# A two-layer decoder on eight cores: the first transfers and casts in another order, and eight up blocks shared by the first two groups

**Profiler page.** How to read it: one execution, slowest core, us unless ns; L and a number is a source line. 1 busy time by engine, 2 the same in 40 slices (tenths; PEclk the granted TensorE clock), 3 DMA queues, 4 the chain that set the end, 5 groups by cost and what they waited for, 6 DMA issues and landing times.

```text
span 3168.3 us, 47747 instructions; the slowest of 8 cores (3162.6 to 3168.3 us)
## 1 busy us (share of the span) xinstructions
PE 3070.1 (97%) x15968; PEld 1428.2 (45%) x15968; DVE 1500.1 (47%) x2395; ACT 1554.8 (49%) x2803; POOL 853.8 (27%) x519
## 2 busy tenths in 40 slices
PE   6889999999999999999999999999999999999998
PEld 2444444444444444545444444444444434444443
DVE  3641445355354453544535454453545445363515
ACT  4664435536455464554545435454543545454443
POOL 1330214123141241321413305051321505142223
PEclk9999999999999999999999999999999999999999
DMA  9849875869868697685554737355463636446342
GB/s 289 191 131 204 249 235 162 216 172 246 221 173 224 172 242 218 175 218 173 207 190 147 246 120 236 120 194 186 149 223 131 238 107 216 167 160 223 123 163 92
DMA packets 91342, 597.62 MB, mean 189 GB/s; under 512 B 10496, under 2 KB 11008, under 8 KB 31232
## 3 DMA queue, kind: packets, MB, share of 16 engines
q1 hardware_dynamic: 77184, 498.41, 45.9%
q0 software_dynamic: 13920, 96.15, 16.4%
HBM read 583.18 MB, written 93.85 MB: 214 GB/s over the span
## 4 chain that ended last, share of the span: by engine, by line
PE 83%; DVE 6%; issue 4%; ACT 4%; DMA 2%; POOL 1%; DVEq 0%; ACTq 0%; SPq 0%; POOLq 0%
PE ps L679 26%; PE ps L696 24%; PE ps L726 6%; PE ps L905 5%; PE ps L918 3%; PE ps L791 3%; PE ps L801 3%; PE ps L811 3%; PE ps L711 2%; PE ps L740 1%; DMA h<-ws 1%; ACT ar L1462 1%; PE ps L938 1%; PE ps L928 1%; PE ps L978 1%
## 5 line engine op out<-in xcount | busy, mean ns | idle before, releaser
L679 PE MATMUL ps<-xT,ring 128*128 128x512 bf16 x4096 | 943.7, 380 | 1.2 <-ACT xT L1318 0.8
L696 PE MATMUL ps<-ring,ar 128*128 128x512 bf16 x4096 | 944.2, 379 | 0.0
L679 PEld LDWEIGHTS ps<-xT,ring 128*128 128x128 bf16 x4096 | 395.6, 98 | 464.9 <-issue 11.3
L696 PEld LDWEIGHTS ps<-ring,ar 128*128 128x128 bf16 x4096 | 386.6, 98 | 464.7 <-issue 38.4
L1565 POOL TENSOR_TENSOR h<-h,lnr_sb 128x1024 f32<-128x1024 f32 x128 | 317.1, 2477 | 667.2 <-ACT h L1331 634.6
L1282 ACT ACTIVATE tmpa<-ps 128x512 f32<-128x512 f32 x512 | 302.2, 591 | 360.0 <-PE ps L679 359.6
L1568 POOL TENSOR_TENSOR h<-h,lnr_sb 128x1024 f32<-128x1024 f32 x128 | 317.9, 2484 | 18.9 <-POOL h L1565 0.9
L1013 DVE TENSOR_TENSOR ar<-tmpa,ps 128x512 bf16<-128x512 f32 x128 | 87.7, 685 | 393.0 <-ACT tmpa L1282 393.0
L1286 ACT ACTIVATE ar<-tmpa 128x512 bf16<-128x512 f32 x384 | 242.2, 631 | 37.3 <-ACT tmpa L1282 2.6
L905 PE MATMUL ps<-ring,xT 128*128 128x512 bf16 x1024 | 240.1, 382 | 10.5 <-DVE fbuf L1246 6.0
L726 PE MATMUL ps<-ring,xT 128*128 128x512 bf16 x1024 | 243.1, 383 | 4.2 <-DVE fbuf L1065 2.2
(11 more groups left out here) (140 smaller groups left out, 3391.6 us busy)
## 6 DMA issues: line engine op xcount, KB each, us to landing
ring<-wsb SPq DMA_DIRECT2D x354, 1024.0 KB, 7.1
lnr_sb<-lnr POOLq DMA_DIRECT2D x32, 1024.0 KB, 7.4
wsb<-ring SPq DMA_DIRECT2D x26, 1024.0 KB, 14.3
wsb<-ws POOLq DMA_DIRECT2D x23, 1024.0 KB, 15.5
ring<-ws POOLq DMA_DIRECT2D x20, 1024.0 KB, 16.8
h<-x SPq DMA_DIRECT2D x32, 512.0 KB, 17.3
hmid<-h SPq DMA_DIRECT2D x32, 512.0 KB, 6.4
h<-hmid SPq DMA_DIRECT2D x32, 512.0 KB, 11.0
```

The source lines that it names most:

```text
L679: ins = pe.matmul(ps[b][:], lhsT=wt[:, ((m % 4) * 8 + kc) * 128:((m % 4) * 8 + kc + 1) * 128], rhs=xT[c][:, kc, :], start=(kc == 0), stop= ...
L696: ins = pe.matmul(ps[b][:], lhsT=blk(c, kk)[:, tile_of(t)], rhs=wt[:, half_of(kc)], start=(kk == 0), stop=(kk == 31))
```

**Old kernel.**

- median of 3 runs: 3172.87 us (3171.36 to 3183.86)
- profiled execution: time, span of its slowest core: 3169.88 us, 3168.3 us
- spans of the eight cores: 3162.6 to 3168.3 us
- mean granted TensorE clock: 0.994 to 0.996 of full
- TensorE matmuls busy: 3070.1 us (97%)
- VectorE, ScalarE, GpSimd busy: 1500.1, 1554.8, 853.8 us
- mean DMA rate: 189 GB/s

**Reference program.**

```python
def reference(x, p, ...):
    h = x
    for i in range(DEPTH):                      # DEPTH = 2
        if i == 0:
            mix = gla_mixer(h, ...)             # q, k, v, gate r, low-rank decay; chunked scan; output projection
        else:
            mix = swa_mixer(h, ...)             # 16 query heads, 4 key heads, 128-query blocks
        h = layer_norm(DEEPNORM_ALPHA * h + mix, ln1_g[i], ln1_b[i])
        h = layer_norm(DEEPNORM_ALPHA * h + sqrelu_mlp(h, mlp_w_up[i], mlp_w_down[i]), ln2_g[i], ln2_b[i])
        gate = jax.nn.sigmoid(h @ ple_w_gate[i] + ple_b_gate[i])
        h = h + gate * (p[i] @ ple_w_proj[i])
    return h

def sqrelu_mlp(x, w_up, w_down):                # 1024 -> 4096 -> 1024
    h = jax.nn.relu(x @ w_up)
    return (h * h) @ w_down
```

**Patch.** Four edits. All eight up blocks of layer 0 are now shared by the first two groups: all 32 up steps of group 1 stand ahead of group 0's down projection, and the main list beside the end of group 0 and the mixer of group 2 is group 1's down projection alone. Staged block 1 (v0) is cast ahead of the decay step `da` instead of ahead of the first `v` step. GpSimd issues the load of group 1's input and the casting load of the seventh weight block at the step of the last staged cast, the first once staged block 5 has landed and the second once staged block 6 has; before, the casting load went out once the stage of block 3 had landed, and the input's once five casts were done. SyncE issues the first input block ahead of the small table.

```diff
--- before.py
+++ after.py
@@ -131,7 +131,7 @@
     return key[1] % 2 == 1
 
 
-SHARED_UP = 4
+SHARED_UP = 8
 STAGED = [None] + [(0, name) for name in ("v0", "q0", "k0", "v1", "r0", "r1")]
 HALVED = ("up", "tr", "nrm", "v", "hp", "hc", "ot")
 
@@ -299,7 +299,7 @@
 
     out = [("lx", 0), ("lx", 1)] + [s for s, _ in dense0_steps(0)]
     out.insert(out.index(("ra", 0, 3, 1)), ("lp", 0))
-    needed = [("gkl", 0), ("v", 0, 0, 0), ("v", 0, 2, 0), ("q", 0, 0), ("q", 0, 1), ("v", 0, 2, 1), ("q", 0, 3)]
+    needed = [("gkl", 0), ("da", 0, 0), ("v", 0, 2, 0), ("q", 0, 0), ("q", 0, 1), ("v", 0, 2, 1), ("q", 0, 3)]
     for s, step in enumerate(needed):
         out.insert(out.index(step), ("cv", s))
     out.insert(out.index(("ra", 0, 0, 0)), ("lb", 0))
@@ -1499,14 +1499,16 @@
                 pool.affine_select(out=identb[:], in_=identb[:], pattern=[[-1, 128]], compare_op=ALU.is_equal, fill=0.0, base=0, channel_multiplier=1).then_inc(S["pool_ini"], 1)
                 pool.affine_select(out=mask2[:, 1, :], in_=mask2[:, 1, :], pattern=[[1, 128]], compare_op=ALU.is_ge, fill=0.0, base=0, channel_multiplier=-1).then_inc(S["pool_ini"], 1)
                 pool.affine_select(out=mask2[:, 0, :], in_=mask2[:, 0, :], pattern=[[-1, 128]], compare_op=ALU.is_gt, fill=0.0, base=0, channel_multiplier=1).then_inc(S["pool_ini"], 1)
-                pool.wait_ge(S["stg3"], 16)
-                cast_blocks(behind[-1][6:])
-                pool.wait_ge(S["act_cv"], 5)
-                pool.wait_ge(S["dve_cv"], 5)
-                pool.dma_start(out=blk(1, A_X, 8), in_=xt_d[1]).then_inc(S["lx1"], 16)
                 for i, step in enumerate(order):
                     kind = step[0]
-                    if kind == "lb":
+                    if step == ("cv", 6):
+                        pool.wait_ge(S["stg1"], 32)
+                        pool.wait_ge(S["act_cv"], 5)
+                        pool.wait_ge(S["dve_cv"], 5)
+                        pool.dma_start(out=blk(1, A_X, 8), in_=xt_d[1]).then_inc(S["lx1"], 16)
+                        pool.wait_ge(S["stg2"], 32)
+                        cast_blocks(behind[-1][6:])
+                    elif kind == "lb":
                         pool.wait_ge(S["c_bos"], 16)
                         rows_next(0)
                     elif kind == "lx" and 2 <= step[1] < NG:
@@ -1608,8 +1610,8 @@
                     src = xt_d[0] if s == 0 else ws_d[block_id(STAGED[s])]
                     sp.dma_start(out=stage, in_=src).then_inc(S[name], 16)
 
+                sp.dma_start(out=small[:, 0:SM_ROW], in_=sm_d[:, 0:SM_ROW]).then_inc(S["c_small"], 16)
                 stage_in(0)
-                sp.dma_start(out=small[:, 0:SM_ROW], in_=sm_d[:, 0:SM_ROW]).then_inc(S["c_small"], 16)
                 for s in (1, 2, 3):
                     stage_in(s)
                 for s in (4, 5, 6):
```

**After the run.** The edit hardly moved the run time (+0.26%).

The kernel after takes 3181.58 us (median of 20 runs), the kernel before 3172.3 us in the runs beside them. The ratio is 1.0026, 95% interval [1.0018, 1.0034], so it is slower by some 6 to 11 us. The forecast was 3167 us, 3157 to 3178.

What follows compares the result with a forecast made beforehand. TensorE was taken to bound the kernel, so only its idle time could move: -9 us (start) + 5 (sharing) = -4, and about 2 more for the first input block, so 3172.9 - 6 = about 3167 us, range 3157 to 3178.

Steps and rivals of the forecast that it cites:

- What bounds: Whole kernel: TensorE bounds it, 3070 of 3168 us busy; no matmul added or removed, so only idle TensorE time can move.
- the four spared loads: Shared up blocks: four block loads less bring nothing, since TensorE is full in 280 to 320 us.
- The thin weave: Third group's scan and first group's end: 0.6 main steps per unit of gap instead of 0.93, costing +5 us.
- The discount: Same weave: down projection steps need hardly any evictions, so side chains get through faster than beside up steps; +5 us counted.
- The start: Up to the last staged block at 64.6 us: 4 of 10.5 MB leave, 12 us; after give-backs, -9 us.
- The first input block and the small table: First loads: the input block going ahead of the small table gains about 2 us.
- The strongest way to the other side: Second group's scan's whole 15 us is paid, the start gives back 5 of its 11: 3182 us; no separate chance given.
- the sharing: All eight up blocks shared: spared loads gain nothing, second group's main work shrinks from 48 to 32 steps, costing +5 us.

**Why the forecast of about 6 us faster was wrong: a cost taken too small and a gain that was not passed on.**

The change made the kernel slower by 0.26% ([0.18, 0.34]), that is 6 to 11 us, because the end of the first group and the mixer of the third are now woven into 32 main steps instead of 48. Sharing all eight up blocks alone, with the start as before, gave 1.0032 [1.0019, 1.0044]; the new start alone gave 1.0001 [0.999, 1.0011]. The first decay projection of the fourth group, behind all the moved steps, began 11.5 us later on the profiled core (587.61 us, before 576.09) and 9.9 us later on the mean of the eight, and the profiled core was no later than that at the end.

**What bounds.** The prediction said that TensorE bounds, that no matmul is removed and that only idle time can move. That held: 3070.1 us busy before, 3070.8 after. It also held that the four spared loads bring nothing: TensorE was full in 280 to 320 us before and after, while the DMA share there fell from 1.00 to 0.63.

**The thin weave.** The mechanism was right: fewer main steps between the links of the side chains, so TensorE waits for VectorE and ScalarE. Only its size was off. The prediction took +5 us, a third of the 15.5 us of idle time in the second group's scan (160 to 240 us), because down projection steps need few evictions and should leave the side chains faster. The third group's scan alone went from 1.7 to 10.4 us of idle time in 460 to 540 us, +8.7 us. The discount was the failed term, by its size and not by its sign. In the order lists 15 up steps are woven into the second group's scan and, after the change, 16 down steps into the third's: 15.5 us of idle time against 10.4, two thirds and not one third. Whether the missing evictions made that difference was not taken apart, since the two scans differ in more than that. The rest may be links that wait for one another (a matmul, VectorE, a transpose, ScalarE), which no run shows by itself. Against the kernel before, the company did not change at all: there 24 steps stood in the third group's scan, and they too were all down steps. A run with four shared blocks and the old loads, in which only the 16 up steps stood ahead of the weave, had the same scan waits (3.4, 2.5 and 1.3 us on the same three pairs of instructions). It was 23 us slower, 11.3 us of which were waits for gate weights of its own. Dealing the cover out otherwise (21 instead of 16 steps in the scan, 7 instead of 11 in the first group's end) took the scan's idle time from 10.4 to 4.0 us and gave it back in 380 to 420 us, which went from 2.3 to 6.0; the time stayed at 1.0031. What is short is the number of main steps; that is argued from these counts, and no run gave the scan its old 24 down steps back together with the eight shared blocks.

**The start.** The prediction computed 12 us for 4 MB leaving the stretch, and that was exact for what it computed: the last staged copy runs at 52.43 us instead of 64.71. The failed step was to pass that on to the kernel less 3 us: all 12 were taken back. GpSimd waits, ahead of its gate products, for a round trip of the bias rows (512 KB read, scaled by ScalarE, stored again). On the profiled core of the kernel after the rows landed at 65.4 us and the store took 7.7 us; on the other seven the rows landed at 58.2 to 61.7 us and the store took 10.7 to 14.8 us, where it took 5.6 to 6.5 before the change. Either way the gate products began when they had before: at 74.5 to 76.1 us, and 73.3 to 76.1 before. The chain of waits of the kernel before named that round trip, right behind the staged block; the prediction took it with its 6.50 us and did not ask what it would meet. The two casting loads of GpSimd did leave the stretch of the staged blocks, but into the one behind it: issued at 47.34 and 52.89 us instead of 42.57 and 32.29, they travel beside the round trip, and the DMA share in 60 to 75 us stayed at 0.98 to 1.02. That this is why the store grew fits, and was not tested alone. With the round trip moved behind the gate products the kernel took 3170.49 us, 0.9993 [0.9983, 1.0003]: TensorE did 109 matmuls in 60 to 80 us instead of 43, and then stood 12.0 us for the second half of the output weights. That load took 19.00 us instead of 9.82 and landed at 103.41 instead of 108.21 us. The DMA share in 80 to 100 us was 1.03 in that run and 0.77 in the kernel before the change. Earlier work there met queues that were still full, which fits the longer load; that it is the whole reason was not shown. That the 12 us came out to the tenth is in part luck: the quotient (4 of 10.5 MB) takes it that both casting loads leave the stretch whole, but the first was issued 5 us before the last staged block landed.

**The first input block and the small table.** The prediction and the description of the change name this edit the wrong way round: by the diff SyncE issued the input block first before the change, and now issues the small table (11 KB) first. It was booked at 2 us and gave none. ScalarE needs both for its first copy. The small table landed 2.1 us after its issue instead of 11.2, and the copy began at 12.27 instead of 14.20 us, then bound by the input block. But the small decay weights of GpSimd's queue took longer (21.52 us after issue, 14.3 before), and the decay projection stood 6.7 us for them, at 23.92 instead of 18.55 us. All eight cores show it (20.6 to 21.5 us after, 13.3 to 15.0 before); why the reordering slows these weights stays open. The first value projection began at 24.93 us; before, at 23.98.

**The strongest way to the other side** was named as the thin weave costing its full price of 15 us and the start giving back 5 of 11, at 3182 us (3172.9 + 15 - 5 is 3182.9). The measured 3181.58 us lie next to it by luck: the weave cost some 10 us and not 15, and the start gave 0 and not 5. The two errors of 5 us cancel. Its direction was right, and the range of 3157 to 3178 left it out. The measured terms are 0 for the start instead of -9, 0 for the small table instead of -2, and about +10 for the sharing instead of +5.

**What to carry to other kernels.**

Where one main list covers the latencies of side chains, moving main work forward to save loads takes cover from what follows: price it by a stretch of the same kernel that already runs at the new ratio of main steps to gap, and let the range reach that price: here it was 15.5 us, the forecast took 5, and the runs showed some 10. Before booking earlier landings, follow the chain one link further. Ask of every transfer that the next engine waits for, small ones above all, when it lands and what it travels beside once the large ones are moved. Here the DMA share stayed near 1.0, and the loads that were put off came to travel beside the next small transfer that mattered. When idle time only changes its place as the cover is dealt out otherwise, the amount of cover is the limit.

**What the runs showed of the hardware.**

A small transfer took up to some five times as long beside large ones as in quieter queues. The store of the 512 KB of bias rows took 2.9 us in the run in which it was issued at 84.88 us, behind a DMA share of 0.21 in 80 to 84 us; 5.6 to 6.5 us in the kernel before; and 7.7 to 14.8 us after the change, at a share of 1.00 to 1.02 in 60 to 75 us. The load of the same rows took 32.4 to 34.3 us before the change and 24.7 to 31.7 after, at a share near 1.0. The Trainium skill, "DMA: Bandwidth & Descriptors", section "Rules for kernel authors", says that transfers issued from several engines all run on the same 16 DMA engines and interleave. The rows agree: with GpSimd's casting loads out of the stretch, SyncE's last staged block arrived 12.3 us earlier.

TensorE resumed at its lower clock after a long wait. Behind the waits of 12.0 and 18.0 us for the output weights, the next eight matmuls took 3.57 and 3.52 us, where eight take 1.73 us at the full clock; behind a wait of 2.0 us in the kernel before they took 1.89. The granted clock was 0.54 in 100 to 110 us of the first of these runs and 1.00 in the kernel before. The Trainium skill, "TensorE: Matmul & The Clock Gate", section "Part 1: The HAM clock gate", has the same two levels, 1.2 and 2.4 GHz. So in these two runs one long wait cost almost 2 us more than its length. Waits of about 2 us went either way: in the kernel after the same eight matmuls took 3.54 us behind a wait of 2.16 us on one core and 1.89 us behind one of 2.30 us on another.
